# The first two projection groups of each layer take all products with rounded halves first; x loaded first, first half slab split early

## The chip, the cores and the metric

One core of a Trainium2 chip runs the kernel. It has five instruction streams that run side by side and wait for each other through semaphores: TensorE (PE) multiplies matrices, VectorE (DVE) and ScalarE (ACT) work element by element, GpSimd (POOL) does odd jobs, SyncE (SP) issues the loads. The metric is the device time of one launch in microseconds, the median of the runs. Each engine takes its instructions strictly in the order in which they are written, so the order in the code is the schedule.

## The reference, cut to what matters

Two layers of a diffusion backbone work on 256 latent and 256 context tokens of width 1024. The change lies in the first third of each layer: normalize, modulate, project.

```python
mod = c_act @ w_mod[l] + b_mod[l]
sh1, sc1, ga1, sh2, sc2, ga2 = jnp.split(mod[:, None, :], 6, axis=-1)
h = modulate(rms_norm(xl, norm1_g[l]), sh1, sc1)      # h * (1 + scale) + shift
hc = modulate(rms_norm(xc, norm1_g[l]), sh1c, sc1c)
aq, aff, afb, ai, ag, bp, cq, ck, cv = split_in(h @ w_in[l])
# three mixers (gated recurrence, pooling, attention), then
xl = xl + ga1 * (jnp.concatenate([oa, ob, oc], axis=-1) @ w_out[l])
# then a second modulated norm and a grouped mixture of 16 experts
```

`w_in` is 1024 by 2304. Everything is fp32.

## The kernel before, in words

**How an fp32 product is made.** The projection splits each operand in two: a rounded half (`fp32r`) and a remainder half, the operand less its rounded half. ScalarE writes the rounded half with a copy, VectorE the remainder with a subtraction. TensorE then adds three products into one PSUM bank: rounded by rounded, rounded by remainder, remainder by rounded. For the activations the halves are `h_hi` and `h_lo` (`h_lo` lies in place of `actT`, `h_hi` in place of `rows`), for the weights `in_hi_a`/`in_hi_m` and `in_lo` (in place of the slab in `ring`).

**Staging.** The contraction of 1024 is cut into eight chunks of 128, taken in the order `CHUNKS = (4, 5, 6, 7, 2, 3, 0, 1)`. `w_in` comes in slabs of 512 columns (the second one of 256), 2 MB each, into a ring of two; a slab is split as two halves of four chunks. A group is one output tile: 8 chunks by 3 products, 24 matmuls of 512 columns in the first slab. The first slab makes four groups in layer 0 (512 tokens) and two in layer 1 (256 tokens). A slab that is used up frees its place in the ring (`slab_used`, line 722), and SyncE issues the next load then (line 379).

**The prologue of layer 0.** SyncE issues, in this order, the two conditioning vectors, a block of constants, slabs 0 and 1 of the modulation weights, x, slabs 2 and 3, then the first two `w_in` slabs (lines 397 to 404). For each modulation slab TensorE multiplies it (`mod_slab`, line 615), ScalarE copies the result (`mod_copy`, line 1036), TensorE spreads it over the partitions (`mod_spread`, line 628), and VectorE adds the bias (`mod_out`). After slabs 0 and 1 TensorE also runs a block of dummy matmuls (`kept_busy`, line 639). ScalarE takes the squares of x (line 1063) between the copies of slab 0 and slab 1. VectorE scales the rows of x, and TensorE transposes them into eight banks, one a chunk: six chunks after slab 1, the last two after slab 3, because their banks hold modulation results until then (lines 656 to 665).

**From the banks to the projection.** Each bank is evicted with its modulation into `actT`, the even chunks by ScalarE (line 1082), the odd ones by VectorE (line 1404), two instructions a chunk. ScalarE rounds each chunk (`h_rounded`), VectorE takes its remainder (`h_rest`), and both weave in the two halves of the first `w_in` slab (`in_rounded`, `in_rest`, line 1364) behind the second and the sixth chunk. ScalarE begins only after the last transposes (line 1070). TensorE's first group (`gi == 0`, line 706) waits, chunk by chunk, for the remainder of that chunk, and the second group follows it.

In layer 1 there is no modulation in front of this place, all eight chunks are transposed in one go, and both halves of the first `w_in` slab have been split at the end of layer 0.

In the names of the rows below, `banks` is PSUM, the name behind the arrow first is the moving operand, the second one the stationary operand; many copies have line 1027, a helper, and many VectorE operations line 1330.

## Time and profile before

| | us |
|---|---|
| median of 3 runs (1367.22, 1370.77, 1377.81) | 1370.77 |
| the profiled execution | 1368.54 |
| its span, first to last instruction | 1366.9 |

| engine | busy us | share of the span | instructions |
|---|---|---|---|
| TensorE | 1176.6 | 86% | 6086 |
| VectorE | 921.9 | 67% | 985 |
| ScalarE | 705.8 | 52% | 776 |
| GpSimd | 182.1 | 13% | 170 |

The mean granted clock of TensorE over the span is 0.937 of full speed. Of the page's slices of 34 us the change touches the first two (TensorE 6 tenths busy in each) and the two that hold 770 to 795 us. In the chain that ended last, TensorE holds 26% of the span, VectorE 17%, DMA 14%; the matmuls of the projection, line 716, 2%.

To read it: a busy share is an average over stages with different limits. An idle stretch of TensorE costs time only where what follows waits for TensorE, and the end of such a stretch is named in the timeline by what released it. The granted clock has two levels here, 0.50 (1.2 GHz) and 1.00 (2.4 GHz).

### The profile page before, as it was taken

How to read it: one execution, taken by the hardware profiler on the slowest of the kernel's cores; microseconds unless marked ns; L12 is line 12 of the kernel's file. 1: busy time of each engine (PE TensorE's matmuls, PEld its weight loads, DVE VectorE, ACT ScalarE, POOL GpSimd, SP SyncE). 2: the span in 40 equal slices, each digit the busy share in tenths (PEclk: the TensorE clock that was granted, in tenths of full speed). 3: DMA queues.
4: the chain of work that ended last, by engine and by line, in shares of the span. 5: the costliest groups of instructions: out<-in, count | busy, mean ns of one | idle time of the engine just before them, and what ended most of it. 6: DMA issues, size and time to landing. Idle time of an engine off the chain costs nothing.

```text
span 1366.9 us, 16012 instructions
## 1 busy us (share of the span) xinstructions
PE 1176.6 (86%) x6086; PEld 895.0 (65%) x6086; DVE 921.9 (67%) x985; ACT 705.8 (52%) x776; POOL 182.1 (13%) x170
## 2 busy tenths in 40 slices
PE   6699979879987999999997597787985999999992
PEld 4488835564466788887777486544555788877771
DVE  1436286872264899999992736578445899998982
ACT  2433256620132888787772432355032878877760
POOL 0001160620002000000002010445002000000001
PEclk9799989999997999999998798899997999999996
DMA  9331335314255999999985031535634999999982
GB/s 378 126 124 62 129 133 185 124 62 185 76 233 190 356 416 403 376 395 386 384 339 201 30 124 62 200 124 185 249 121 151 350 383 394 393 382 382 371 315 108
DMA packets 47359, 327.60 MB, mean 240 GB/s; under 512 B 5280, under 2 KB 7584, under 8 KB 17328
## 3 DMA queue, kind: packets, MB, share of 16 engines
q1 hardware_dynamic: 39184, 297.15, 56.6%
q0 software_dynamic: 8096, 29.40, 5.5%
q8 instruction: 50, 0.82, 0.2%
q14 instruction: 29, 0.24, 0.0%
HBM read 300.28 MB, written 26.25 MB: 239 GB/s over the span
## 4 chain that ended last, share of the span: by engine, by line
PE 26%; DVE 17%; DMA 14%; issue 7%; ACT 5%; POOL 2%; DVEq 0%; ACTq 0%; POOLq 0%; PEldq 0%; SPq 0%
PE banks L956 17%; DMA arena<-in_moe_w_down 9%; DVE w_lo L1682 4%; DVE arena L1330 3%; PE banks L866 2%; DVE xs L1688 2%; PE banks L716 2%; DMA ring<-in_w_in 1%; ACT xs L1027 1%; DMA arena<-in_moe_w_up 1%; ACT w_hi L1027 1%; POOL expert_in L561 1%; PE banks L714 1%; DVE arena L1525 1%; ACT acs L1027 1%
## 5 line engine op out<-in xcount | busy, mean ns | idle before, releaser
L1682 DVE TENSOR_TENSOR w_lo<-arena,w_hi 128x2048 fp32r<-128x2048 f32 x192 | 431.7, 2284 | 31.4 <-ACT w_hi L1027 30.9
L1027 ACT ACTIVATE w_hi<-arena 128x2048 fp32r<-128x2048 f32 x192 | 367.7, 1918 | 136.6 <-DMA arena<-in_moe_w_down 43.5
L956 PE MATMUL banks<-w_hi,xs 128*128 128x512 f32 x1024 | 330.5, 393 | 0.6 <-DVE xs L1688 0.6
L956 PEld LDWEIGHTS banks<-w_hi,xs 128*128 128x128 f32 x1024 | 192.7, 188 | 39.8 <-DVE xs L1688 0.8
L956 PE MATMUL banks<-w_lo,xs 128*128 128x512 f32 x512 | 199.6, 390 | 0.0
L956 PE MATMUL banks<-w_hi,acs 128*128 128x512 f32 x512 | 174.4, 405 | 12.1 <-DVE w_lo L1682 6.9
L1027 ACT ACTIVATE arena<-banks 128x512 f32<-128x512 f32 (+3 forms) x108 | 60.2, 570 | 143.8 <-PE banks L716 32.4
L956 PEld LDWEIGHTS banks<-w_hi,acs 128*128 128x128 f32 x512 | 98.1, 192 | 47.6 <-DVE w_lo L1682 17.2
L956 PEld LDWEIGHTS banks<-w_lo,xs 128*128 128x128 f32 x512 | 96.3, 188 | 18.9
L956 PE MATMUL banks<-w_lo,acs 128*128 128x512 f32 x256 | 101.6, 397 | 0.0
L568 POOL DMA_DIRECT2D expert_out<-ring x32 | 17.2, 537 | 594.7 <-issue 594.7
L866 PE MATMUL banks<-ring,actT 128*128 128x512 f32 x192 | 85.9, 608 | 1.7 <-ACT actT L1027 1.1
L639 PE MATMUL banks<-first_c 128*128 128x128 f32 x512 | 74.2, 314 | 10.2 <-issue 5.1
L639 PEld LDWEIGHTS banks<-first_c 128*128 128x128 f32 x512 | 71.6, 228 | 16.5 <-issue 9.8
L716 PE MATMUL banks<-in_lo,h_hi 128*128 128x256 f32 (+1 forms) x224 | 69.7, 311 | 0.0
L866 PEld LDWEIGHTS banks<-ring,actT 128*128 128x128 f32 x192 | 37.1, 195 | 49.5 <-issue 47.8
L468 POOL TENSOR_TENSOR small<-small 128x4 f32<-128x4 f32 (+2 forms) x12 | 23.6, 1965 | 276.8 <-DVE small L1374 146.2
L1027 ACT ACTIVATE arena<-arena 64x512 f32<-64x512 f32 (+3 forms) x84 | 43.9, 533 | 30.3 <-DVE arena L1330 19.2
L1330 DVE TENSOR_TENSOR arena<-banks,mod 128x512 f32<-128x512 f32 x12 | 8.3, 692 | 73.4 <-PE banks L866 73.4
L1330 DVE TENSOR_TENSOR arena<-arena 128x512 f32<-128x512 f32 (+5 forms) x64 | 48.9, 764 | 11.9 <-ACT arena L1027 9.9
L956 PEld LDWEIGHTS banks<-w_lo,acs 128*128 128x128 f32 x256 | 49.3, 192 | 9.1
L806 PE MATMUL banks<-arena 128*128 128x256 f32 x168 | 41.6, 400 | 10.8 <-ACT arena L1027 10.8
(196 smaller groups left out, 1815.0 us busy)
## 6 DMA issues: line engine op xcount, KB each, us to landing
arena<-in_moe_w_gate SPq DMA_DIRECT2D x64, 1024.0 KB, 7.7
arena<-in_moe_w_up SPq DMA_DIRECT2D x64, 1024.0 KB, 8.4
arena<-in_moe_w_down SPq DMA_DIRECT2D x64, 1024.0 KB, 7.0
ring<-in_w_mod SPq DMA_DIRECT2D x20, 2048.0 KB, 8.0
ring<-in_w_in SPq DMA_DIRECT2D x8, 2048.0 KB, 7.3
expert_out<-ring POOLq DMA_DIRECT2D x32, 512.0 KB, 8.8
arena<-in_w_mod SPq DMA_DIRECT2D x4, 2048.0 KB, 17.0
ring<-in_w_out SPq DMA_DIRECT2D x4, 2048.0 KB, 8.2
```

Source lines behind the costliest of these rows:

```text
L468: E.step(g.tensor_tensor(dst, src, mhalf[:, 0:src.shape[-1]] if len(src.shape) == 2 else mhalf[:, 0:src.shape[1] * src.shape[2]].rearrange ...
L561: g.indirect_dma_start(out=X_s, out_offset=bass.IndirectOffsetOnAxis(ap=idx[:, c, i:i + 1], axis=0), in_=rows[:, i, :], in_offset=None).th ...
L568: pool.dma_start(Y_s[bass.ds(at, P), :], y_e).then_inc(S["ystore"], 16)
L639: mm(ps[bank][:, 0:P], ident[:], ident[:], start=True, stop=True)
L716: last = mm(b[:, 0:tk[1] - tk[0]], a[u][:, j * P:(j + 1) * P], w[t][:, tk[0]:tk[1]], start=start, stop=stop)
L806: last = mm(level_bank(l, v, j)[:, c * 2 * P:(c + 1) * 2 * P].rearrange("p (a t) -> p a t", a=2), KP[v % 2][:, c, j * P:(j + 1) * P], QP[v ...
L866: last = mm(ps[g_ % 4][:], actT[:, k, i * P:(i + 1) * P], w[:, k, :], start=(k == 0), stop=(k == KD - 1))
L956: last = mm(bank, act2[:, a, ka, :], w[b][:, k, 512 * h:512 * h + 512], start=(ka == 0 and a + b == 0), stop=(ka == kk - 1 and a == 1))
L1027: return A(o, i, ACT.Copy)
L1330: E.step(v.tensor_tensor(o, a, b, op), name)
L1682: v.tensor_tensor(w_lo[:, i % 6], raw[:, i % 6, :], w_hi[:, i % 4].bitcast(f32), ALU.subtract).then_inc(S["w_rest"], 1)
L1688: v.tensor_tensor(xs[:, e % 2, 1], xT[:, :, bass.ds(at, P)], xs[:, e % 2, 0].bitcast(f32), ALU.subtract).then_inc(S["x_rest"], 1)
```

## The change

Four things are moved. On SyncE's queue the load of x goes ahead of all modulation slabs, and ScalarE takes the squares of x before the copy of slab 0. The first half of the first `w_in` slab is rounded on ScalarE before it waits for the modulation, and split on VectorE behind its first two evictions. Evictions, roundings and remainders stand in a new order on both engines: two evictions first on each, and ScalarE waits for the last transposes only behind them. On TensorE the first two groups become a pair with two banks: first, chunk by chunk, the products of `h_hi` with both halves of the weights for both groups, 32 matmuls, then the products of `h_lo`, 16 matmuls; the first matmuls wait for the rounded chunk and no longer for its remainder.

```diff
--- before.py
+++ after.py
@@ -397,9 +397,8 @@
             sp.dma_start(cond[:, 0, :], T["c"][0].rearrange("(p k) -> p k", k=KD)).then_inc(S["cond_in"], 16)
             sp.dma_start(cond[:, 1, :], T["c_ctx"].rearrange("(p k) -> p k", k=KD)).then_inc(S["cond_in"], 16)
             sp.dma_start(first_c[:], T["first_c"]).then_inc(S["modc_in"], 16)
+            sp.dma_start(x_sb[:], T["rows_in"].rearrange("p (i d) -> p i d", i=NT)).then_inc(S["x_in"], 16)
             for s in range(4):
-                if s == 2:
-                    sp.dma_start(x_sb[:], T["rows_in"].rearrange("p (i d) -> p i d", i=NT)).then_inc(S["x_in"], 16)
                 sp.dma_start(early[s], T["w_mod"][0, s].rearrange("p (k n) -> p k n", k=KD)).then_inc(es[s], 16)
             slabs(2)
             sp.dma_start(second_c[:], T["second_c"]).then_inc(S["consts"], 16)
@@ -697,14 +696,37 @@
                     n[0] += 1
                     jobs = [(c, None) for c in tc] + [(None, j) for j in (range(NT if s in (1, 4) else nt2) if tk else ())]
                     nq = nt2 * P if s == 2 else TT
+                    if q == 0:
+                        pair = [group(), group()]
+                        E.wait("xt_v", 4 * l + 1)
+                        for ki, k in enumerate(CHUNKS):
+                            h = k < 4
+                            if ki % 4 == 0:
+                                E.wait("in_rest", 10 * l + h + 1)
+                            E.next("h_round")
+                            for b, (c, j) in zip(pair, jobs):
+                                x = h_hi[:, k, j * P:(j + 1) * P]
+                                mm(b, x, in_hi(l, h)[:, k % 4, :], start=(ki == 0), stop=False)
+                                mm(b, x, in_half(l, h, in_lo)[:, k % 4, :], start=False, stop=False)
+                        for b, (c, j) in zip(pair, jobs):
+                            for ki, k in enumerate(CHUNKS):
+                                if b is pair[0]:
+                                    E.next("h_rest")
+                                last = mm(b, h_lo[:, k, j * P:(j + 1) * P], in_hi(l, k < 4)[:, k % 4, :], start=False, stop=(ki == KD - 1))
+                                if ki == 3 and (c, j) == jobs[-1]:
+                                    last.then_inc(S["in_used"], 1)
+                            last.then_inc(S["proj"], 1)
+                            gi += 1
+                        if len(jobs) == 2:
+                            pe.wait_ge(S["proj"], E.n["proj"])
+                            pe.sem_inc(S["slab_used"], 1)
+                        jobs = jobs[2:]
                     for c, j in jobs:
                         b = group()
                         for ki, k in enumerate(CHUNKS):
                             h = 2 * q + (k < 4)
-                            if (c, j) == jobs[0] and ki % 4 == 0:
+                            if q and (c, j) == jobs[0] and ki % 4 == 0:
                                 E.wait("in_rest", 10 * l + h + 1)
-                            if gi == 0:
-                                E.next("h_rest")
                             w = [z[:, k % 4, :] for z in (in_hi(l, h), in_half(l, h, in_lo))]
                             a = [h_hi[:, k, :], h_lo[:, k, :]]
                             for u, t in ((0, 0), (0, 1), (1, 0)):
@@ -1052,8 +1074,6 @@
 
             for l in range(L):
                 nt2 = NT if l == 0 else SEQ // P
-                if l == 0:
-                    mod_copy(0, 0)
                 E.wait("x_in", 16)
 
                 def squares(tiles, ts, jb):
@@ -1063,32 +1083,38 @@
                         E.step(A(jb, x_sb[:, ts[i], :], ACT.Square, accum_out=ss[:, i:i + 1]), "sqs")
                 squares(NT, range(NT), junk2 if l else junk)
                 if l == 0:
-                    for s in range(1, 4):
+                    for s in range(4):
                         mod_copy(0, s)
+                    in_rounded(0, 0)
                     E.wait("mod_ev", 4)
                 E.wait("xt", 2 * l + 1)
-                E.wait("xt", 2 * l + 2)
+
+                def h_evicted(k):
+
+                    for s in range(2):
+                        last = A(actT[:, k, SEQ * s:SEQ * s + SEQ].rearrange("p (i t) -> p i t", i=NT),
+                                 ps[k].rearrange("p (i s t) -> p i s t", i=NT, s=2)[:, :, s, :], ACT.Identity,
+                                 bias=modn[:, l, 0, k, s:s + 1], scale=modn[:, l, 1, k, s:s + 1])
+                    E.step(last, "xt_a")
 
                 def h_rounded(k):
 
                     if k % 2:
                         E.next("xt_v")
-                    else:
-                        E.wait("xt_a", E.n["xt_a"])
                     copy(h_hi[:, k, :], actT[:, k, :]).then_inc(S["h_round"], 1)
-                for ki, k in enumerate(CHUNKS):
-                    if k % 2 == 0:
-                        for s in range(2):
-                            last = A(actT[:, k, SEQ * s:SEQ * s + SEQ].rearrange("p (i t) -> p i t", i=NT),
-                                     ps[k].rearrange("p (i s t) -> p i s t", i=NT, s=2)[:, :, s, :], ACT.Identity,
-                                     bias=modn[:, l, 0, k, s:s + 1], scale=modn[:, l, 1, k, s:s + 1])
-                        last.then_inc(S["xt_a"], 1)
-                        E.up("xt_a")
-                    if ki:
-                        h_rounded(CHUNKS[ki - 1])
-                    if l == 0 and ki in (1, 5):
-                        in_rounded(0, ki // 4)
-                h_rounded(CHUNKS[KD - 1])
+                h_evicted(4)
+                h_evicted(6)
+                E.wait("xt", 2 * l + 2)
+                h_rounded(4)
+                h_rounded(5)
+                h_evicted(2)
+                h_rounded(6)
+                h_rounded(7)
+                if l == 0:
+                    in_rounded(0, 1)
+                h_evicted(0)
+                for k in (2, 3, 0, 1):
+                    h_rounded(k)
                 if l == 0:
                     E.next("lbd")
                     E.step(A(lbe[:, 0:8], lbe[:, 0:8], ACT.Exp), "lbx")
@@ -1396,20 +1422,27 @@
 
                     E.next("h_round")
                     v.tensor_tensor(h_lo[:, k, :], actT[:, k, :], h_hi[:, k, :].bitcast(f32), ALU.subtract).then_inc(S["h_rest"], 1)
-                for ki, k in enumerate(CHUNKS):
-                    if k == 1:
-                        E.wait("xt", 2 * l + 2)
-                    if k % 2 == 1:
-                        for s in range(2):
-                            last = v.tensor_scalar(actT[:, k, SEQ * s:SEQ * s + SEQ].rearrange("p (i t) -> p i t", i=NT),
-                                                   ps[k].rearrange("p (i s t) -> p i s t", i=NT, s=2)[:, :, s, :],
-                                                   modn[:, l, 1, k, s:s + 1], modn[:, l, 0, k, s:s + 1], ALU.mult, ALU.add)
-                        last.then_inc(S["xt_v"], 1)
-                    if ki >= 2:
-                        h_rest(CHUNKS[ki - 2])
-                    if l == 0 and ki in (3, 7):
-                        in_rest(0, ki // 4)
-                for k in CHUNKS[KD - 2:KD]:
+                def h_evicted(k):
+
+                    for s in range(2):
+                        last = v.tensor_scalar(actT[:, k, SEQ * s:SEQ * s + SEQ].rearrange("p (i t) -> p i t", i=NT),
+                                               ps[k].rearrange("p (i s t) -> p i s t", i=NT, s=2)[:, :, s, :],
+                                               modn[:, l, 1, k, s:s + 1], modn[:, l, 0, k, s:s + 1], ALU.mult, ALU.add)
+                    last.then_inc(S["xt_v"], 1)
+                h_evicted(5)
+                h_evicted(7)
+                if l == 0:
+                    in_rest(0, 0)
+                h_rest(4)
+                h_rest(5)
+                h_evicted(3)
+                h_rest(6)
+                h_rest(7)
+                E.wait("xt", 2 * l + 2)
+                h_evicted(1)
+                if l == 0:
+                    in_rest(0, 1)
+                for k in (2, 3, 0, 1):
                     h_rest(k)
                 if l == 0:
```

On TensorE, the first projection group of layer 0 before: three products a chunk, the third with the remainder `h_lo`.

```order
L644 MATMUL banks<-first_c,rows 128x128 x8
L716 MATMUL banks<-in_hi_a,h_hi 128x512
L716 MATMUL banks<-in_lo,h_hi 128x512
L716 MATMUL banks<-in_hi_a,h_lo 128x512
L716 MATMUL banks<-in_hi_a,h_hi 128x512
```

The same place now, from the last of the 32 products with `h_hi` on; these alternate between lines 709 and 710 for all eight chunks and both groups.

```order
L709 MATMUL banks<-in_hi_m,h_hi 128x512
L710 MATMUL banks<-in_lo,h_hi 128x512
L715 MATMUL banks<-in_hi_a,h_lo 128x512 x4
L715 MATMUL banks<-in_hi_m,h_lo 128x512 x4
L715 MATMUL banks<-in_hi_a,h_lo 128x512 x4
L715 MATMUL banks<-in_hi_m,h_lo 128x512 x4
L738 MATMUL banks<-in_hi_a,h_hi 128x512
```

The sixteen products with `h_lo` moved from every third place to the end of the pair, eight for each group; groups 2 and 3 (line 738) are as before.

On ScalarE, layer 0, from the squares of x to the last rounding, before (`parts` is the copy of a modulation slab's result).

```order
L1027 ACTIVATE parts<-banks 128x512
L1063 ACTIVATE arena,small<-x_sb 128x1024 x4
L1027 ACTIVATE parts<-banks 128x512 x3
L1082 ACTIVATE actT<-banks,modn 128x256 x2
L1027 ACTIVATE h_hi<-actT 128x512
L1027 ACTIVATE in_hi_a<-ring 128x2048
L1082 ACTIVATE actT<-banks,modn 128x256 x2
L1027 ACTIVATE h_hi<-actT 128x512 x2
```

And now.

```order
L1083 ACTIVATE arena,small<-x_sb 128x1024 x4
L1049 ACTIVATE parts<-banks 128x512 x4
L1049 ACTIVATE in_hi_a<-ring 128x2048
L1095 ACTIVATE actT<-banks,modn 128x256 x4
L1049 ACTIVATE h_hi<-actT 128x512 x2
L1095 ACTIVATE actT<-banks,modn 128x256 x2
L1049 ACTIVATE h_hi<-actT 128x512 x2
L1049 ACTIVATE in_hi_m<-ring 128x2048
```

The squares went ahead of slab 0's copy, the rounding of the half slab ahead of the evictions, and two chunks are evicted before the first is rounded.

On VectorE, layer 0, from the first eviction to the second half slab, before.

```order
L1404 TENSOR_SCALAR actT<-banks,modn 128x256 x2
L1398 TENSOR_TENSOR h_lo<-actT,h_hi 128x512
L1404 TENSOR_SCALAR actT<-banks,modn 128x256 x2
L1398 TENSOR_TENSOR h_lo<-actT,h_hi 128x512
L1364 TENSOR_TENSOR in_lo<-ring,in_hi_a 128x2048
```

And now.

```order
L1428 TENSOR_SCALAR actT<-banks,modn 128x256 x4
L1390 TENSOR_TENSOR in_lo<-ring,in_hi_a 128x2048
L1424 TENSOR_TENSOR h_lo<-actT,h_hi 128x512 x2
L1428 TENSOR_SCALAR actT<-banks,modn 128x256 x2
L1424 TENSOR_TENSOR h_lo<-actT,h_hi 128x512 x2
L1428 TENSOR_SCALAR actT<-banks,modn 128x256 x2
L1390 TENSOR_TENSOR in_lo<-ring,in_hi_m 128x2048
```

The first `in_lo` stands behind two evicted chunks and no remainder; before, two remainders, each of which waits for ScalarE's rounding, stood ahead of it.

## Rows read from the trace of the kernel before

**Rows 1.** Waits, TensorE, 50 to 140 us: waited for, us, times, longest.

```profile
PE banks L716 <- DVE in_lo L1364: 9.4, 2, 8.0
```

**Rows 2.** Waits, TensorE, 770 to 880 us, layer 1.

```profile
PE banks L716 <- DVE h_lo L1398: 3.1, 2, 2.7
```

**Rows 3.** Timeline, 46 to 71 us, layer 0: start, duration, work; idle before in brackets.

```profile
46.29 0.99 DVE L1404 TENSOR_SCALAR actT<-banks,modn 128x256 f32<-128x256 f32 x2
...
46.31 1.73 PE L644 MATMUL banks<-first_c,rows 128*128 128x128 f32 x8 [0.55 <-DVE modn L1349]
...
49.21 0.63 ACT L1027 ACTIVATE h_hi<-actT 128x512 fp32r<-128x512 f32 x1
...
49.75 1.89 ACT L1027 ACTIVATE in_hi_a<-ring 128x2048 fp32r<-128x2048 f32 x1
...
49.87 0.69 DVE L1398 TENSOR_TENSOR h_lo<-actT,h_hi 128x512 fp32r<-128x512 f32 x1 [2.59 <-ACT h_hi L1027]
...
53.71 2.28 DVE L1364 TENSOR_TENSOR in_lo<-ring,in_hi_a 128x2048 fp32r<-128x2048 f32 x1
...
56.05 0.80 PE L716 MATMUL banks<-in_hi_a,h_hi 128*128 128x512 f32 x1 [8.01 <-DVE in_lo L1364]
...
57.49 0.63 PE L716 MATMUL banks<-in_hi_a,h_hi 128*128 128x512 f32 x1
...
57.92 0.63 PE L716 MATMUL banks<-in_lo,h_hi 128*128 128x512 f32 x1
...
62.47 0.50 PE L716 MATMUL banks<-in_hi_m,h_hi 128*128 128x512 f32 x1 [1.40 <-DVE in_lo L1364]
...
70.53 0.39 PE L716 MATMUL banks<-in_hi_m,h_lo 128*128 128x512 f32 x1
```

**Rows 4.** Timeline, 774 to 792 us, the same place of layer 1.

```profile
774.89 1.02 ACT L1082 ACTIVATE actT<-banks,modn 128x256 f32<-128x256 f32 x2 [9.62 <-PE banks L644]
...
777.44 0.76 PE L716 MATMUL banks<-in_hi_a,h_hi 128*128 128x512 f32 x1 [2.67 <-DVE h_lo L1398]
...
789.35 1.23 DVE L1364 TENSOR_TENSOR in_lo<-ring,in_hi_a 128x1024 fp32r<-128x1024 f32 x1 [4.00 <-ACT in_hi_a L1027]
...
790.47 0.39 PE L716 MATMUL banks<-in_hi_m,h_lo 128*128 128x512 f32 x1
...
791.16 0.36 PE L716 MATMUL banks<-in_hi_m,h_hi 128*128 128x256 f32 x1 [0.30 <-PE banks L716]
```

**Rows 5.** Timeline, TensorE, prologue.

```profile
10.49 3.64 PE L615 MATMUL banks<-arena,cmix 128*32 128x512 f32 x16 [10.49 <-DMA arena<-in_w_mod]
...
20.68 2.96 PE L615 MATMUL banks<-arena,cmix 128*32 128x512 f32 x16
...
31.21 3.73 PE L644 MATMUL banks<-first_c,rows 128*128 128x128 f32 x24
...
34.86 1.92 PE L615 MATMUL banks<-arena,cmix 128*32 128x512 f32 x16
...
39.56 3.37 PE L615 MATMUL banks<-arena,cmix 128*32 128x512 f32 x16
```

**Rows 6.** Timeline, ScalarE, prologue: copies of the modulation and squares of x.

```profile
14.25 0.60 ACT L1027 ACTIVATE parts<-banks 128x512 f32<-128x512 f32 x1 [10.82 <-PE banks L615]
...
20.25 1.06 ACT L1063 ACTIVATE arena<-x_sb 128x1024 f32<-128x1024 f32 x1 [5.40 <-DMA x_sb<-in_rows_in]
...
24.97 0.60 ACT L1027 ACTIVATE parts<-banks 128x512 f32<-128x512 f32 x1
...
43.03 0.60 ACT L1027 ACTIVATE parts<-banks 128x512 f32<-128x512 f32 x1 [5.53 <-PE banks L615]
```

**Rows 7.** Windows of 1 us: busy time by engine, PEclk, DMA share, GB/s.

```profile
60.00:61.00 1.00, 1.00 (x4) 0.52 (x2) 1.00 (x2) 0.98 (x2) 0.00 (x0) 0.81 0.00 0
...
61.00:62.00 1.00, 0.07 (x1) 0.00 (x0) 1.00 (x1) 0.57 (x1) 0.00 (x0) 1.00 0.00 0
...
780.00:781.00 1.00, 1.00 (x5) 0.77 (x4) 1.00 (x3) 1.00 (x3) 0.00 (x0) 0.71 0.00 0
```

## The prediction

> **What bounds the kernel now.** I read the waits of TensorE in the projection stage of each layer first, then the timeline around the longest of them, then the prologue backwards from there, and last the granted clock. The waits show where the change can pay. In layer 0 the first projection group's matmuls stood still for 9.4 us in two waits, both for `in_lo`, the remainder half of the first `w_in` slab [rows 1]. In layer 1 the same line waited 3.1 us in two waits, for `h_lo` [rows 2]. Behind these groups TensorE runs without such gaps to the end of the first slab, and the next slabs are issued when a slab is used up. So what counts is the start of the last matmul of group 1: 70.53 in layer 0 [rows 3], 790.47 in layer 1 [rows 4]. All that follows is released by semaphores of that work, so I carry a shift there unchanged to the end of the program.
>
> **The load order.** Every large load of the prologue is 2 MB and they stand in one queue. The first slab's matmuls start at 10.49, when it has landed [rows 5], and the squares of x start at 20.25, when x, third in the queue, has landed [rows 6]. Two places apart, 9.76 us, so 4.88 us a place. With x first, slab 0 takes slab 1's place: TensorE starts at 15.37, +4.88. Slab 1 then lands at 20.25, before TensorE is free for it at about 25.6, and later slabs keep their places.
>
> What comes back: slab 1's matmuls end at 20.68 + 2.96 = 23.64 [rows 5], but ScalarE copies their result only at 24.97, behind the squares [rows 6]. Slab 0's copy came 14.25 - (10.49 + 3.64) = 0.12 after its matmuls. With x first the squares run from 10.5 to 15.2 (24.97 - 20.25 = 4.72 long), before slab 0 is in, so slab 1's copy also waits 0.12: 1.33 - 0.12 = 1.21 returned. The rest of the chain is unchanged, two dummy blocks, spreads, transposes, slabs 2 and 3. Net +4.88 - 1.21 = **+3.7**: the modulation that ended before 46.29 [rows 3] ends at 50.0.
>
> The Trainium skill's "DMA: Bandwidth & Descriptors" (Two DMAs through the same engine are not ordered) says that the place in a queue orders starts and not completions. The trace so far lands them in order; what the rule would do here is rival 1.
>
> **Layer 0, up to the first matmul.** Before, the two evictions of VectorE start at 46.29, and the first matmul at 56.05 right behind `in_lo` (53.71 + 2.28) [rows 3]: 9.76 us. Now the rounding of the half slab on ScalarE (1.89 [rows 3]) stands behind its fourth modulation copy, 43.03 + 0.60 [rows 6] + 3.7 = 47.3, so it runs from 47.3 to 49.2, inside the 2.7 us in which that copy's spread and modulation finish anyway. Its slab stands three places behind slab 1, as before, and lands near 20.25 + 3 x 4.88 = 34.9. Were it late, up to 1.89 us of this would return to the path. VectorE does two evictions of 0.99, then `in_lo`, 2.28, and 0.06 to the matmul: 4.3 us, at 54.3. ScalarE evicts two chunks first (1.02 each [rows 4]), waits for the second transposes (1.73 from 50.0 [rows 3], so 51.7) and rounds chunk 4 by 50.1 + 2.04 + 0.63 = 52.8: earlier than 54.3, no wait. Gain 9.76 - 4.3 = 5.4.
>
> **Layer 0, the pair.** VectorE goes on with four `h_lo` (0.69), two evictions (0.99) and the second `in_lo` (2.28) [rows 3]: 7.0 us, to 61.3. The rounding under that second `in_lo` stands on ScalarE behind two evictions, four h_hi and one more eviction, 50.1 + 3 x 1.02 + 4 x 0.63 + 1.89 = 57.6, in time for 59.0. In the meantime 16 matmuls on the first half slab can run. Their spacing at the clock's low level is 57.92 - 57.49 = 0.43, so they take 6.9 us at the worst and are done by 61.2. From 61.3 the 32 others run: the last h_hi rounding is done near 61, the last remainder near 64, both before they are wanted. At the high level the mean over the 35 steps from 62.47 to 70.53 is 0.23 [rows 3], so the last starts at 61.3 + 31 x 0.23 = 68.4 against 70.53: **-2.1** for layer 0, load order included.
>
> The choice is the level in those 32. Before, it rose within 60 to 61, some 4 us after the first matmul, and stayed up through the 1.4 us gap to 62.47 [rows 3, 7]; I take the high level. All low is the other end: 61.3 + 31 x 0.43 = 74.6, **+4.1**.
>
> **Layer 1.** No load moves, both half slabs are split already. ScalarE evicts two chunks before its first rounding instead of one: 774.89 + 2.04 + 0.63 = 777.6, so TensorE starts at 777.7 instead of 777.44 [rows 4]. But it no longer waits for `h_lo`. Up to 780.6, where the clock rose [rows 7], 7 matmuls at 0.43, then 41 at 0.23: the last starts at 777.7 + 3.0 + 9.2 = 789.9, against 790.47: **-0.55**. The release of the first half slab (`in_used`) falls 4 matmuls before the end of group 1 instead of 12, 8 x 0.23 = 1.8 later against that end. Behind it the next slab's second half is rounded and split; this ended at 789.35 + 1.23 = 790.58, ahead of that slab's first matmul at 791.16 [rows 4], and now ends at 790.58 + 1.8 - 0.55 = 791.8. TensorE starts that slab at 790.6 with 12 matmuls of half the width on its first half, 1.4 us, and asks for the second at 792.0. So I cost it at nothing, and a few tenths if it slips. The sixteen h_lo products are the same matmuls in another order; nothing is added.
>
> **Sum.** -2.1 - 0.55 = -2.65. The profiled execution took 1368.54, which gives 1365.9. The median of the three runs is 1370.77, 2.2 above it, which gives 1368.1. I take the middle of both, 1369.65 - 2.65 = **1367.0**. The bounds: the load order costs nothing at best and 4.88 at worst, the pair lies between -2.1 and +4.1. A measurement of this kernel tells 1%, 13.7 us, from no change; all of this is below it.
>
> **Rivals.**
> 1. *x and slab 0 land together*, at 15.37, instead of one after the other. Then the squares last until 15.37 + 4.72 = 20.1, and slab 0's copy, now behind them on ScalarE, starts there instead of at 15.37 + 3.64 + 0.12 = 19.13: 1.0 later, sum -1.65, 1368.0. For it: nothing in the kernel forces the order. Against: 10.49 and 20.25 fit whole places. 0.10.
> 2. *No gain*: the prologue's clock falls otherwise because its pauses move. Slab 2's matmuls took 1.92, slab 3's 3.37 for the same work [rows 5]; slab 2 at the lower level costs 1.45, and the 24 transposes at the rate of the 8 later ones (1.73 [rows 3], so 5.2 against 3.73) another 1.5. Together 2.9, sum +0.3: 1369.9. For it: everything before 50.0 moves against the clock. Against: the dummy blocks before the transposes remain. 0.15.
> 3. *Slower*: the clock stays low in the pair. TensorE now starts after a pause of 2.6 us and meets a second pause, of up to 1.3 us, at the second `in_lo`; if the level is not up by 61.3 and stays low, the pair ends 4.1 late, with layer 1's -0.55 that makes +3.5: 1373.2. The point that decides is whether the level is high when the second half begins. Against it: a pause of 1.4 at the same place before kept the level [rows 3, 7]. 0.10.
> 4. *More gain*: slab 3 runs at slab 2's level, -1.45: 1365.5. 0.10.
>
> The Trainium skill's "TensorE: Matmul & The Clock Gate" (HAM oscillation — how this bites in real kernels) says that idle stretches between bursts of matmuls bring the lower clock back, and that a loop should close them. The change shortens one such stretch and opens a small one; the rule is rival 3 if the small one decides, and the trace of the pause before 62.47 speaks against that.
>
> **Numbers.** Forecast 0.55, with its own range 1364 to 1370 (the spread between the profiled execution and the median, and a few tenths per term). Range over the cases: **1361 to 1374**: the lower end is a load order that costs nothing (1367.0 - 3.7 = 1363.3) less the 2.2 between profiled execution and median, the upper one is rival 3 with a little over. Faster by over 1% would need under 1357, slower over 1384.5; no case reaches either, and I leave 0.03 to each, 0.94 to no change.
>
> **What would show it.** First matmul of the projection near 54.3 and the last of group 1 near 68.4 in layer 0; near 777.7 and 789.9, less the 2.1, in layer 1. The squares at about 10.5, slab 0 at 15.4, slab 1's copy directly behind its matmuls. TensorE's wait for `in_lo` 2.6 and at most 1.3 us instead of 8.0 and 1.4. If slab 0 starts earlier than 15, or the modulation ends later than 51, the first part is wrong; if the granted clock is low beyond 61, the second.

## The result, and the profile after

The changed kernel takes 1359.0 us, the median of 13 runs (1350.65 to 1365.5), against 1370.58 for the kernel before in 13 runs on the same chip: ratio 0.9924, 95% interval 0.990 to 0.9949. Two repetitions gave 0.9904 (0.987 to 0.9938) and 0.995 (0.9921 to 0.9979). Weighted by their intervals that is 0.993, about 10 us. The forecast of 1367.0 expected 2.65 us, and its range ended at 1361: the gain is real, under 1%, and larger than the range allowed.

The profiled execution of the changed kernel took 1365.5, the slowest of its 13, with a span of 1363.8 against 1366.9. A difference of 3.1 there looks like the forecast; it isn't the gain, as shown below.

Timeline of the changed kernel, prologue and first projection groups: start, duration, work; idle before in brackets.

```profile
10.41 1.06 ACT L1083 ACTIVATE arena<-x_sb 128x1024 f32<-128x1024 f32 x1 [6.96 <-DMA x_sb<-in_rows_in]
...
15.37 3.64 PE L614 MATMUL banks<-arena,cmix 128*32 128x512 f32 x16 [15.37 <-DMA arena<-in_w_mod]
...
29.45 2.08 PE L627 MATMUL banks<-first_c,parts 128*64 128x2 f32 x16 [0.78 <-ACT parts L1049]
...
34.95 2.85 PE L643 MATMUL banks<-first_c,rows 128*128 128x128 f32 x24
...
42.43 1.92 PE L614 MATMUL banks<-arena,cmix 128*32 128x512 f32 x16
...
45.10 1.91 ACT L1049 ACTIVATE in_hi_a<-ring 128x2048 fp32r<-128x2048 f32 x1
...
47.73 1.90 DVE L1428 TENSOR_SCALAR actT<-banks,modn 128x256 f32<-128x256 f32 x4
...
49.54 2.28 DVE L1390 TENSOR_TENSOR in_lo<-ring,in_hi_a 128x2048 fp32r<-128x2048 f32 x1
...
51.74 1.29 DVE L1424 TENSOR_TENSOR h_lo<-actT,h_hi 128x512 fp32r<-128x512 f32 x2
...
51.92 0.77 PE L709 MATMUL banks<-in_hi_a,h_hi 128*128 128x512 f32 x1 [2.75 <-DVE in_lo L1390]
...
58.30 0.50 PE L709 MATMUL banks<-in_hi_m,h_hi 128*128 128x512 f32 x1 [0.87 <-DVE in_lo L1390]
...
64.82 1.07 PE L715 MATMUL banks<-in_hi_m,h_lo 128*128 128x512 f32 x4
```

Everything starts later up to the transposes (34.95 against 31.21), but the transposes take 2.85 instead of 3.73 and slab 3 1.92 instead of 3.37 [rows 5]. So the modulation ends only 1.44 later, at 47.73 against 46.29 [rows 3], and the pair's last matmul, the last of four from 64.82 on, starts at 65.50 against 70.53. TensorE's waits in the same stretches as [rows 1, 2]:

```profile
PE banks L709 <- DVE in_lo L1390: 3.6, 2, 2.8
```

```profile
PE banks L709 <- ACT h_hi L1049: 2.8, 1, 2.8
```

9.4 us of waiting in layer 0 became 3.6. In layer 1 the 3.1 us for `h_lo` are gone, and one wait of 2.8 for `h_hi` stands there.

Where did the rest of the profiled execution's gain go? Matmul by matmul it leads by 5.0 us from the pair on, through both mixers, until well into the layer-0 expert stage, and loses it there: from first to last expert matmul it took 297.2 us, against 290.5 before and 288.8 and 288.3 in two other executions of the same kernel. ScalarE's waits for loads in that stage, before, changed, and the third execution of the changed kernel (waited for, us, times, longest):

```profile
ACT w_hi L1027 <- DMA arena<-in_moe_w_down: 16.4, 20, 2.0
ACT w_hi L1027 <- DMA arena<-in_moe_w_gate: 14.0, 15, 2.8
ACT w_hi L1027 <- DMA arena<-in_moe_w_up: 13.2, 19, 1.6
```

```profile
ACT w_hi L1049 <- DMA arena<-in_moe_w_down: 24.1, 21, 2.3
ACT w_hi L1049 <- DMA arena<-in_moe_w_up: 14.4, 24, 3.2
ACT w_hi L1049 <- DMA arena<-in_moe_w_gate: 12.6, 15, 1.8
```

```profile
ACT w_hi L1049 <- DMA arena<-in_moe_w_down: 16.2, 19, 2.4
ACT w_hi L1049 <- DMA arena<-in_moe_w_gate: 12.8, 14, 2.8
ACT w_hi L1049 <- DMA arena<-in_moe_w_up: 11.3, 17, 1.7
```

43.6, 51.1 and 40.3 us: the loads came later in that one execution. This is scatter of a stage that the change doesn't touch, so I judge each kernel by its own two stages in the trace and by comparisons in many runs, not by the profiled span.

### The profile page after: what moved, and what is told of

It is laid out like the page before. It is cut to its first block, busy times and chain, and to the rows that moved or that the text cites. A ratio compares the mean times of both kernels' runs of the same rounds, so it can differ in the third digit from the quotient of the medians.

```text
span 1363.8 us, 16015 instructions
## 1 busy us (share of the span) xinstructions
PE 1179.4 (86%) x6086; PEld 895.6 (66%) x6086; DVE 920.6 (68%) x985; ACT 707.0 (52%) x776; POOL 184.4 (14%) x170
## 4 chain that ended last, share of the span: by engine, by line
PE 28%; DVE 16%; DMA 13%; issue 7%; ACT 5%; POOL 2%; DVEq 0%; ACTq 0%; POOLq 0%; PEldq 0%; SPq 0%
PE banks L978 19%; DMA arena<-in_moe_w_down 9%; DVE w_lo L1715 4%; DVE arena L1356 3%; PE banks L888 2%; DVE xs L1721 2%; ACT xs L1049 1%; DMA arena<-in_moe_w_up 1%; ACT w_hi L1049 1%; DMA ring<-in_w_in 1%; PE banks L738 1%; POOL expert_in L560 1%; PE banks L736 1%; DVE arena L1558 1%; ACT acs L1049 1%
## 5 line engine op out<-in xcount | busy, mean ns | idle before, releaser
L638 PE MATMUL banks<-first_c 128*128 128x128 f32 x512 | 74.3, 314 | 10.4 <-issue 5.4
L888 PEld LDWEIGHTS banks<-ring,actT 128*128 128x128 f32 x192 | 37.1, 195 | 49.4 <-issue 47.7
L738 PE MATMUL banks<-in_lo,h_hi 128*128 128x256 f32 (+1 forms) x192 | 56.0, 292 | 0.0
L1232 ACT ACTIVATE arena<-x_sb 128x1024 f32<-128x1024 f32 x6 | 6.3, 1056 | 85.2 <-DVE x_sb L1356 85.2
```

The source lines that it names most:

```text
L638: mm(ps[bank][:, 0:P], ident[:], ident[:], start=True, stop=True)
L738: last = mm(b[:, 0:tk[1] - tk[0]], a[u][:, j * P:(j + 1) * P], w[t][:, tk[0]:tk[1]], start=start, stop=stop)
L888: last = mm(ps[g_ % 4][:], actT[:, k, i * P:(i + 1) * P], w[:, k, :], start=(k == 0), stop=(k == KD - 1))
```

## The experiments

Times of the layer-0 stages from each run's trace. "Copy wait" is TensorE's wait for the copy of slab 1's result, "mod." the end of the modulation, "pair" the start of the last matmul of group 1. "First product" and "half 2" are the first matmuls on either half of the slab. The last column is layer 1: from the first transpose to the same matmul; it includes the transposes, which took 5.1 to 6.6 and which the change does not touch.

| run | copy wait | transposes | slab 3 | mod. | first product | half 2 | pair | layer 1 |
|---|---|---|---|---|---|---|---|---|
| before | 1.98 | 3.73 | 3.37 | 46.3 | 56.05 | 62.47 | 70.53 | 21.99 |
| before, again | 2.41 | 3.32 | 3.52 | 46.0 | 55.94 | 62.36 | 72.01 | 20.88 |
| x first only | 0.78 | 2.87 | 1.92 | 47.6 | 57.18 | 63.59 | 71.66 | 22.19 |
| changed | 0.78 | 2.85 | 1.92 | 47.7 | 51.92 | 58.30 | 65.50 | 19.49 |
| changed, again | 0.78 | 2.85 | 1.92 | 47.2 | 51.34 | 57.72 | 64.88 | 19.45 |
| changed, third | 0.78 | 2.87 | 1.92 | 47.2 | 51.34 | 57.71 | 64.87 | 21.46 |
| layer 0 only | 0.77 | 3.30 | 1.92 | 45.6 | 49.82 | 56.27 | 63.33 | 21.52 |
| late split | 0.78 | 3.30 | 1.92 | 46.0 | 53.55 | 60.13 | 67.18 | 19.56 |
| no pair | 0.78 | 2.85 | 1.93 | 46.6 | 51.45 | 57.87 | 65.94 | 21.32 |
| x third | 3.12 | 3.02 | 3.37 | 45.7 | 49.84 | 56.23 | 63.36 | 21.40 |
| x third, no pause | 0.92 | 2.85 | 1.92 | 42.5 | 46.70 | 53.08 | 60.24 | 21.73 |
| x second | 0.78 | 2.84 | 1.92 | 42.3 | 46.43 | 52.80 | 59.98 | 20.99 |
| x second, again | 0.78 | 2.85 | 1.92 | 41.7 | 45.84 | 52.21 | 59.38 | 21.73 |
| x second, filled | 0.78 | 2.85 | 1.92 | 42.8 | 46.94 | 53.31 | 60.47 | 19.36 |

**The changed kernel again**, twice, no edit.

> The changed kernel once more, for a second profile. Theory A: the gain is made in the two projection stages, about 5 us in layer 0 and 4 us in layer 1, and the expert stages only vary from execution to execution (layer 0's took 290.5 us in the profiled execution before and 297.2 after). Then the last matmul of the pair starts again at 65 to 68 us in layer 0, its layer-1 counterpart stands about 4 us better still against layer 0's expert stage, that expert stage is between 288 and 297 us, and the time is 9 to 11 us under the kernel before. Theory B: the earlier start of the expert stage costs it time by itself. Then its length is near 297 us again, and the time is 3 to 5 us under the kernel before.

> The changed kernel a third time, beside the two others of this call. Theory (the change gains about 6.7 us at the end of the layer-0 pair and 0.6 to 2.5 in layer 1): ratio to the kernel before 0.990 to 0.994, 8 to 14 us under it; modulation ends at 46 to 48, the pair's last matmul starts at 63 to 65.5, slab 3 takes 1.9 at the high clock level. Rival (the prediction was right, and the earlier comparisons were luck of the expert stages): ratio 0.997 to 0.999, 2 to 4 us under it.

Measured: 1358.05 (ratio 0.9904, 0.987 to 0.9938) and 1360.45 (0.995, 0.9921 to 0.9979). The first is 14.5 us under the kernel before, more than either theory said; the second 6.1, between its theory and the rival. The last matmul of the pair starts at 65.50, 64.88 and 64.87 in the three executions, and the layer-0 expert stage of 288.8 and 288.3 speaks against theory B. A gain of 2.65 would be 0.998: all three intervals exclude it, the third only just.

**The kernel before again**, one execution.

> The kernel before once more, for a second profile of it. Theory A, that only the two projection stages differ and the rest varies from execution to execution: the last matmul of group 1 starts 24 us after the modulation's end in layer 0 and 21.5 to 22.2 us after the first transpose of layer 1, as in the first profile (24.2 and 22.0), while the four stretches outside sum to 1240 to 1255 us (1248.0 in the first profile). Theory B, that the change also shortens the stretches outside: they sum to 1248 or more again, above the mean of the changed kernels (1245.7).

Measured: 1368.4, the pair at 72.01; here the granted clock fell once more within the second half, behind a wait of 1.81 (0.50 from 63 to 66). So 70.53 is no outlier on the slow side.

**x first, on the kernel before.**

```diff
+            sp.dma_start(x_sb[:], T["rows_in"]...)
             for s in range(4):
-                if s == 2:
-                    sp.dma_start(x_sb[:], T["rows_in"]...)
...
-                if l == 0:
-                    mod_copy(0, 0)
                 E.wait("x_in", 16)
...
-                    for s in range(1, 4):
+                    for s in range(4):
                         mod_copy(0, s)
```

> The kernel before with nothing changed but the load of x at the front and the squares of x ahead of slab 0's copy. Theory A: the modulation ends 3.7 us later than before (near 50 us) if the clock falls as before, and the time is 2 to 4 us above the kernel before. Theory C: the prologue's clock gives back 2 to 3 us of it, the modulation ends at 47 to 48 us, and the time is within 1.5 us of the kernel before.

Measured: 1370.49, ratio 0.9991 (0.9963 to 1.0018). Slab 0 starts at 15.47, but the modulation ends at 47.6, 1.3 later than before and not 3.7. Alone the load order gives nothing measurable, either way.

**x third, with the rest of the change.**

```diff
             for s in range(4):
+                if s == 2:
+                    sp.dma_start(x_sb[:], T["rows_in"]...)
...
+                if l == 0:
+                    mod_copy(0, 0)
                 E.wait("x_in", 16)
...
-                    for s in range(4):
+                    for s in range(1, 4):
                         mod_copy(0, s)
```

> The changed kernel with the load of x back behind slabs 0 and 1, and slab 0's copy back ahead of the squares; all else as changed. Theory A, by which the new load order costs what a queue place costs: the first slab's matmuls start at 10.5, the pair of layer 0 ends 3 to 4 us earlier than in the changed kernel (near 62 us), and the time is 12 to 14 us under the kernel before. Theory C, by which the higher clock in the prologue of the changed kernel (slab 3's matmuls 1.92 instead of 3.37 us, the transposes 2.85 instead of 3.73) comes from the new load order and its shorter pauses: the pair ends at 65 us or later, and nothing is gained against the changed kernel.

Measured: 1359.46, ratio 0.9902 (0.9867 to 0.9937), next to 1358.05 for the changed kernel on the same chip: no difference that can be told, though the pair starts its last matmul 1.5 to 2.1 earlier in the trace. The new order of the evictions, splits and products makes the gain; the load order does not.

**The change in layer 0 only**: layer 1 takes the old order on all three engines.

```diff
-                    if q == 0:
+                    if q == 0 and l == 0:
                         pair = [group(), group()]
...
```

> The changed kernel with layer 1's evictions, roundings and first two groups in the order of the kernel before. Theory A, layer 1 is worth about 4 us: the time is about 4 us above the changed kernel, 5 to 6 under the kernel before; from the first eviction of layer 1 to the last matmul of group 1 it takes 15 to 16 us (15.8 before, 14.2 changed). Theory D, by which the 4 us in layer 1 were mostly the clock of that one execution: the same time as the changed kernel within 1.5 us.

Measured: 1359.75, ratio 0.9928 (0.9895 to 0.996), against 1358.05 with layer 1. Layer 0 carries most of the gain. What layer 1 adds can't be told from the times; in the trace it takes 15.9 from the first eviction to the last matmul of group 1 here, in the old order, as in the kernel before (15.8), against 14.2 changed.

**The early split undone**: ScalarE rounds the half slab behind the first two chunk roundings.

```diff
                         mod_copy(0, s)
-                    in_rounded(0, 0)
...
                 h_rounded(4)
                 h_rounded(5)
+                if l == 0:
+                    in_rounded(0, 0)
```

> The changed kernel, but ScalarE rounds the first half slab behind its first two roundings of chunks instead of ahead of the modulation's end. If the early split is what brings the first matmul forward, that matmul comes 7.6 us after the modulation's end instead of 4.2, and the last of the pair 21.5 us after it instead of 17.7. If the order of TensorE's products alone did it, both stay within 1 us of the changed kernel.

Measured: 1360.52 in one execution. From the end of the modulation to the pair's last matmul 67.18 - 46.04 = 21.1, against 17.8, 17.7 and 17.7 in the changed kernel and 24.2 before (26.1 in the second execution, with its fall of the clock). By this one execution the early split is worth 3.4.

**The pair undone** on TensorE, the other engines as changed.

```diff
-                    if q == 0:
+                    if False:
                         pair = [group(), group()]
...
-                            if q and (c, j) == jobs[0] and ki % 4 == 0:
+                            if (c, j) == jobs[0] and ki % 4 == 0:
                                 E.wait("in_rest", 10 * l + h + 1)
+                            if gi == 0:
+                                E.next("h_rest")
```

> The changed kernel, but TensorE takes its groups one by one with all three products a chunk, as before; loads, evictions and splits stay as changed. By the theory that the early split gives the larger share and the order of the products the smaller one: layer 0's first matmul waits for the first remainder, 4.9 us after the modulation's end, and the last of group 1 starts 19.5 us after it, 1.8 later than in the changed kernel and 4.7 earlier than before. By the rival, that the order of products is the whole gain: 23 us or more after it.

Measured: 1368.45 in one execution. That is not the worth of the pair: its layer-0 expert stage took 295.7 us. The stage itself took 65.94 - 46.63 = 19.3, so the pair is worth 1.6, by one execution too. Of the 6.5 us between 24.2 and 17.7, 3.4 + 1.6 are accounted for by these two, if they simply add up; the remaining 1.5 is left to the new order of evictions and remainders, which was not tried by itself.

**x second**: x between slabs 0 and 1, the squares between the copies of these two slabs.

```diff
             for s in range(4):
+                if s == 1:
+                    sp.dma_start(x_sb[:], T["rows_in"]...)
...
+                if l == 0:
+                    mod_copy(0, 0)
                 E.wait("x_in", 16)
...
-                    for s in range(4):
+                    for s in range(1, 4):
                         mod_copy(0, s)
```

> The changed kernel with the load of x between slabs 0 and 1, and the squares between their copies. If the queue's places count 4.9 us each: the first slab starts at 10.5, slab 1's copy waits for nothing, slab 1 lands at 20.3 just before it is wanted, the modulation ends near 45 us (46.2 before, 47.1 to 47.7 changed, up to 3 less or more by the clock), the pair 17.7 us later, near 62.5, and the time is 1 to 3 us under the changed kernel, 12 to 15 under the kernel before. If the clock settles it (the longer pauses of this order bring the lower level back for slab 3), the modulation ends at 46.5 to 48, and nothing is gained.

> The load of x stands between modulation slabs 0 and 1, the squares between the copies of these slabs; all else as in the changed kernel. Theory (each slab place that the path waits for costs 4.9, and the clock level holds in slab 3 when x comes ahead of slab 1): slab 0 starts at 10.5, slab 3 takes 1.9, modulation ends near 42.3, the pair's last matmul starts near 60, 4 to 5 us ahead of the changed kernel, and the time is 3 to 6 us under the changed kernel's in the same call. Rival (the 4.8 us of the first run were scatter of the later stages): pair near 60 but the time within 1.5 us of the changed kernel's. Second rival: slab 3 falls to the low level here too at times (3.4), pair near 62.

Measured: 1353.22 (ratio 0.9887, 0.9821 to 0.9953) and 1351.36 (0.9889, 0.9856 to 0.9921), the second next to 1360.45 of the changed kernel on the same chip. It beats both kernels. Slab 0 starts at 10.47 again, x lands half a microsecond after ScalarE has copied slab 0's result, no copy waits behind the squares, and the pair's last matmul starts at 59.98 and 59.38, 4.9 to 6.1 ahead of the changed kernel's three executions. The 62.5 first expected left out that slab 3 runs at the high level here. The 9 us between those two medians are more than this; I carry the 5 to 6.

**x second, with dummies in layer 1** between the transposes and the pair: six, which the profile shows as twelve matmuls.

```diff
                         E.wait("xt_v", 4 * l + 1)
+                        if l:
+                            kept_busy(5, 6)
```

> As the run with x second, and in layer 1 six dummy matmuls into a bank that nothing reads stand between the transposes and the pair, so that TensorE does not idle there. In two executions with the pair order the clock fell as the pair began, and from the first transpose to the pair's last matmul it took 21.0 and 21.4; in three where it stayed high 19.5. Theory (the clock level after that pause decides): 19.4 to 19.7 here, and up to 1.5 us less time than the run with x second whenever that one falls. Rival A: the dummies delay the pair, 20 to 20.5, and the time is the same or up to 1 us longer. Rival B: the level falls all the same, 21 or more.

Measured: 1354.21, ratio 0.9923 (0.9899 to 0.9947): not less than the 1351.36 without. Layer 1 took 19.36, as the first theory asked, and the dummies did not delay the pair. But this doesn't show that the dummies did it. Timeline of layer 1, x second again (with ScalarE's first evictions) and then filled:

```profile
756.41 6.60 PE L644 MATMUL banks<-first_c,rows 128*128 128x128 f32 x32 [12.69 <-DVE rows L1418]
...
762.89 2.07 ACT L1098 ACTIVATE actT<-banks,modn 128x256 f32<-128x256 f32 x4 [9.69 <-PE banks L644]
...
765.76 0.76 PE L710 MATMUL banks<-in_hi_a,h_hi 128*128 128x512 f32 x1 [2.76 <-ACT h_hi L1050]
...
777.46 1.07 PE L716 MATMUL banks<-in_hi_m,h_lo 128*128 128x512 f32 x4
```

```profile
753.65 5.31 PE L644 MATMUL banks<-first_c,rows 128*128 128x128 f32 x32 [12.34 <-DVE rows L1420]
...
759.98 1.58 PE L639 MATMUL banks<-first_c 128*128 128x128 f32 x12 [1.02 <-DVE actT L1433]
761.70 0.47 PE L712 MATMUL banks<-in_hi_a,h_hi 128*128 128x512 f32 x1
```

The transposes, ahead of the dummies, already took 5.31 instead of 6.60, as in the changed kernel's execution (5.43) whose clock held through the pause without any dummies. In the pair order it held in all three executions with transposes that short (see the part on layer 1 below), so this one execution doesn't test the dummies. The verdict is inconclusive.

**x third without the pause**: as x third, but slab 1's copy goes ahead of the last square.

```diff
+                        if l == 0 and i == 3:
+                            mod_copy(0, 1)
                         E.step(A(jb, x_sb[:, ts[i], :], ACT.Square, ...), "sqs")
...
-                    for s in range(1, 4):
+                    for s in range(2, 4):
                         mod_copy(0, s)
```

> The load of x back in third place as in the run with x third, but ScalarE copies slab 1's result ahead of the last square of x instead of behind it. In the three executions with x third, TensorE waited 2.0 to 3.1 us for that copy, the granted clock rose only within the first transposes, and fell again in slab 3, which took 3.4 to 3.5; in the ten with x first or second it waited 0.8, the level was up before the transposes began, and slab 3 took 1.9. Theory (that pause decides the level in slab 3): the wait for the copy is under 1.5, the first transposes take 2.9, slab 3 takes 1.9, modulation ends at 42.5 to 44, the pair's last matmul starts at 60 to 62, and the time is about that of the runs with x second. Rival (the place of the load decides, by what it does to the times of the slabs, and the pause does not): slab 3 takes 3.4 again, modulation ends near 45, the pair's last matmul starts near 63 and the time is that of the run with x third.

Timeline of TensorE, x third:

```profile
25.64 2.08 PE L628 MATMUL banks<-first_c,parts 128*64 128x2 f32 x16 [3.12 <-ACT parts L1050]
...
31.23 3.02 PE L644 MATMUL banks<-first_c,rows 128*128 128x128 f32 x24
...
38.88 3.37 PE L615 MATMUL banks<-arena,cmix 128*32 128x512 f32 x16
```

and x third without the pause:

```profile
24.43 2.08 PE L628 MATMUL banks<-first_c,parts 128*64 128x2 f32 x16 [0.92 <-ACT parts L1050]
...
29.73 2.85 PE L644 MATMUL banks<-first_c,rows 128*128 128x128 f32 x24
...
37.21 1.92 PE L615 MATMUL banks<-arena,cmix 128*32 128x512 f32 x16
```

The wait ahead of the spread of slab 1's result fell from 3.12 to 0.92, and slab 3, some 13 us later, took 1.92 instead of 3.37, with the same load order. The granted clock during slab 3, x third and then without the pause (PEclk is the number after the brackets):

```profile
38.90:42.20 3.30, 3.30 (x17) 0.57 (x16) 0.33 (x2) 0.00 (x0) 0.00 (x0) 0.55 0.99 400
```

```profile
37.30:39.10 1.80, 1.80 (x16) 0.32 (x16) 0.33 (x2) 0.00 (x0) 0.00 (x0) 1.00 0.98 405
```

So it is the pause behind the squares that goes with the level, and not the place of the load; the two runs that part them are one execution each. How a pause 13 us earlier does it is not shown. What the traces show in between: with the pause the level rose only within the first transposes (0.50 in 30 to 31, 0.69 in 31 to 32; they start at 31.23), without it before them (0.80 in 29 to 30; they start at 29.73). The modulation ends at 42.5 and the pair's last matmul starts at 60.24, as with x second. The time is 1357.84, ratio 0.9931 (0.9898 to 0.9964); this interval overlaps that of x second (0.9856 to 0.9921), and the two traces are alike up to the pair, so I read no difference into it. But it overlaps that of x third (0.9867 to 0.9937) as well: the 3.1 us that the pair gains on x third are seen in the trace and not in the time.

## Why the prediction was wrong

**The load order, +3.7: the term that was mis-sized.** Its first part held step by step. The squares start at 10.41 (predicted 10.5), slab 0 at 15.37 (15.37), its copy at 19.13 (19.13), slab 1's copy follows its matmuls at once, and the first transposes start 34.95 - 31.21 = 3.74 later (3.7). Then the step "the rest of the chain is unchanged" failed. The transposes gave back 3.73 - 2.85 = 0.88 and slab 3 3.37 - 1.92 = 1.45, so the modulation ended 1.44 late instead of 3.7. The removed wait of ScalarE's copy, which I priced at 1.21 us, was also a pause of TensorE, and the clock's level went with it: with the pause slab 3 took 3.4 to 3.5 in three executions of three, without it 1.9 in eleven of eleven. My rival 4 named the slab's 1.45, at 0.10, as a chance event and without its cause.

The Trainium skill's "TensorE: Matmul & The Clock Gate" (HAM oscillation — how this bites in real kernels) says that idle stretches between bursts bring the lower clock back. I had weighed it at the pair alone. At the copy the trace of x third agrees: the level fell within the pause of 3.12 (0.90 in 24 to 25, 0.50 in 25 to 26). But with the pause cut to 0.92 it fell too, in the short matmuls behind it (0.50 in 26 to 27), and what the pause changed, slab 3, lies 13 us later; that this too follows from the rule is argued, not shown.

Rival 1 did not happen: x landed at 10.4, a place ahead of slab 0. Rival 2 expected the prologue's clock to lose where it won.

**First product, 4.3 us after the modulation**: 51.92 - 47.73 = 4.2, and 4.2 in the repetitions. Right, with the split on ScalarE (45.10 to 47.0) inside the modulation's wait, as said.

**Half 2, 7.0 later**: 6.4. Two remainders in a row took 1.29 (51.74 above) where I had counted 2 x 0.69, and each next instruction starts some 0.08 before that sum has run out: 51.74 + 1.29 = 53.03, and the evictions behind it start at 52.95. The stretch from half 2 to the last matmul took 7.2 (predicted 7.1): the clock held through the pause of 0.87, as I chose, and rival 3 did not happen. It was a real risk: in the second execution of the kernel before, the level fell at this place behind a wait of 1.81, and the stretch took 9.65 instead of 8.06. In the changed kernel:

```profile
58.30:65.50 7.20, 7.20 (x31) 5.93 (x32) 4.25 (x16) 2.51 (x4) 0.00 (x0) 1.00 0.01 2
```

Layer 0 thus gained 5.0 in the profiled pair of executions instead of 2.1: 2.3 of the difference by the clock in the prologue, 0.6 by VectorE.

**Layer 1, -0.55.** The waits went as said: from the first eviction to the first product 776.82 - 773.94 = 2.9 (predicted 2.8). The step that failed is "up to 780.6, where the clock rose", taken over from before. In three of the eight executions of the pair order without dummies the level held through the pause, and in the other five it fell. Changed, then its third execution, the first 3 us of the pair:

```profile
776.90:780.60 3.70, 3.70 (x16) 2.73 (x16) 3.70 (x8) 3.64 (x8) 0.00 (x0) 1.00 0.00 0
```

```profile
768.10:771.20 3.10, 3.10 (x8) 2.42 (x9) 3.10 (x6) 3.07 (x7) 0.00 (x0) 0.50 0.00 0
```

The transposes and the first eviction before (the rest is in [rows 4]), and changed up to the last matmuls:

```profile
768.48 6.29 PE L644 MATMUL banks<-first_c,rows 128*128 128x128 f32 x32 [13.73 <-DVE rows L1389]
...
774.65 0.99 DVE L1404 TENSOR_SCALAR actT<-banks,modn 128x256 f32<-128x256 f32 x2 [3.86 <-PE banks L644]
```

```profile
768.64 5.43 PE L643 MATMUL banks<-first_c,rows 128*128 128x128 f32 x32 [12.20 <-DVE rows L1415]
...
773.94 2.07 ACT L1095 ACTIVATE actT<-banks,modn 128x256 f32<-128x256 f32 x4 [8.51 <-PE banks L643]
...
776.82 0.47 PE L709 MATMUL banks<-in_hi_a,h_hi 128*128 128x512 f32 x1 [2.75 <-ACT h_hi L1049]
...
787.44 1.07 PE L715 MATMUL banks<-in_hi_m,h_lo 128*128 128x512 f32 x4
```

The change begins at the first eviction. From there to the last matmul of group 1 the old order took 790.47 - 774.65 = 15.8 before, and 15.8 to 15.9 in its three other executions with all engines in the old order, at either level. The pair order took 788.12 - 773.94 = 14.2 (788.12 is the last of the four from 787.44 on) in the three executions where the level held and 15.0 to 15.3 in the five where it fell. So the term measured -0.6 to -0.9 with the fall that I had assumed, near the forecast, and -1.6 without it, as in the profiled execution. The other 0.9 of the 21.99 - 19.49 = 2.5 there lies ahead of the change: the transposes took 5.43 instead of 6.29, and these scatter from 5.1 to 6.5 in the old order too.

What decides the level, with a pause of 2.7 to 2.8 in both cases, stays open, but the traces show what goes with it in the pair order. Where the level held, it had risen 3.3 to 3.6 us after the first transpose, and the transposes took 5.4 to 5.5; where it fell, it had risen 5.0 to 6.0 us after it, and they took 6.1 to 6.6. The old order shows that this is no rule: with 5.1 and 5.2 us of transposes the first product still ran at the high level, and the level fell within the first group. The release of the half slab that I costed at nothing cost nothing: the next slab starts 0.69 after the pair's last matmul, as before.

**The sum and the range.** With the stages as measured in the profiled executions, -5.0 and -2.5, my own base of 1369.65 gives 1362.1, and 1363.0 with layer 1's own -1.6. Averaged over the executions of the same kernel, layer 0 gained 71.3 - 65.1 = 6.2 and layer 1 21.4 - 20.1 = 1.3, together 7.5 of about 10. Both sums still lie inside the range. What took the median below 1361 is the rest, 2 to 3 us, and whether that is scatter is not settled: the untouched stretches of the changed kernel sum to between 1264 and 1279 us in its three executions, those of the kernel before to 1274 in both of its. The range was also too narrow in itself: it let each clock level move by itself and by one step only, and gave layer 1 no lower bound at all. That the gain stays within 1% was right.

## What to carry to other kernels

A wait of one engine that makes TensorE pause has two prices, the wait and the clock level of what follows; when a change removes or opens a pause, give every later short burst of matmuls both levels as bounds, not only the burst next to it. Put a load ahead of the first weights only if its consumer would otherwise stand in front of something on the path: here the second place gave the freed copy without the delay of the first slab. And do not read a gain of a few us off two profiled spans when a load-bound stage elsewhere scatters by more; compare the changed stages, and take the whole from many runs.

## What the runs showed of the hardware

With a pause of TensorE of 2.0 to 3.1 us ahead of a block of short matmuls and dummies, 16 matmuls some 13 us later took 3.4 to 3.5 instead of 1.9, with other bursts in between (three executions of three); with one of 0.8 to 0.9 they took 1.9 (eleven of eleven). In layer 1 nearly equal pauses of 2.7 to 2.8 left the level up in some executions and brought it down in others; in the pair order it held where it had risen 3.3 to 3.6 us into the transposes before the pause, and fell where it had risen 5.0 to 6.0 us into them. At the start of the program the granted clock of the profile can't be taken at its word: in the kernel before it reads 1.00 from 17 to 20.7, and the block of dummies there took 3.78, as long as the second block (3.79), where it reads 0.50. The same expert stage took 288 to 297 us in executions of one kernel, with 40 to 51 us of waiting for loads.
